# A Trainium2 mixer and 32-expert layer: the memory of the rows' sum holds two weight chunks once, and the last expert runs at an ordered place of 64 slots

**Trace summary.** One profiled execution on the slowest core, in us unless ns is written; L12 is line 12 of the kernel. 1 busy time (PEld: TensorE's weight loads), 2 busy tenths in 40 slices (PEclk: granted clock), 3 DMA queues, 4 the chain that ended last, 5 costly groups with the idle time before them and its releaser, 6 DMA issues.

```text
span 1739.2 us, 36172 instructions
## 1 busy us (share of the span) xinstructions
PE 1693.4 (97%) x15794; PEld 984.1 (57%) x15795; DVE 673.1 (39%) x1060; ACT 361.5 (21%) x643; POOL 71.3 (4%) x89
## 2 busy tenths in 40 slices
PE   9999999999999999999999999999999999999997
PEld 7887778898888885344444344343344343344344
DVE  4247355527333453334234333332332332332434
ACT  4244322227532231110101101011011011011011
POOL 1000000000000004100000000000000000000000
PEclk9999999999999999999999999999999999999999
DMA  5422164421232397899999999999999999999991
GB/s 191 134 73 73 37 200 121 121 79 38 98 107 96 136 355 285 332 399 383 398 405 401 400 408 394 407 408 392 405 409 395 406 405 396 404 404 393 404 372 60
DMA packets 97402, 492.37 MB, mean 283 GB/s; under 512 B 12592, under 2 KB 14832, under 8 KB 47648
## 3 DMA queue, kind: packets, MB, share of 16 engines
q1 hardware_dynamic: 92416, 479.42, 71.3%
q0 software_dynamic: 3776, 8.54, 1.7%
q10 hardware_dynamic: 1056, 2.16, 0.6%
HBM read 480.20 MB, written 8.96 MB: 281 GB/s over the span
## 4 chain that ended last, share of the span: by engine, by line
PE 41%; DMA 13%; SPq 6%; issue 1%; DVE 1%; ACT 0%; POOL 0%; DVEq 0%
PE psum L2023 23%; PE psum L2032 11%; DMA expert_chunk<-in_expert_w_down 6%; SPq L1779 5%; DMA expert_chunk<-in_expert_w_gate_up 3%; PE psum L1967 3%; DMA expert_chunk_late<-in_expert_w_down 3%; PE psum L1985 1%; SPq L1773 1%; PE psum L1996 1%; PE psum L2040 1%; PE psum L2016 1%; PE psum L2150 0%; PE psum L281 0%; SPq L1857 0%
## 5 line engine op out<-in xcount | busy, mean ns | idle before, releaser
L2023 PE MATMUL psum<-expert_chunk,rowsT 128*32 128x512 f32 x2896 | 330.9, 595 | 7.0 <-DMA expert_chunk<-in_expert_w_gate_up 6.7
L1978 DVE TENSOR_TENSOR added_rowsT<-added_rowsT,psum 128x512 f32<-128x512 f32 x240 | 148.8, 682 | 390.2 <-PE psum L1967 390.2
L2023 PE MATMUL psum<-expert_chunk_late,rowsT 128*32 128x512 f32 x2096 | 239.8, 595 | 5.4 <-DMA expert_chunk_late<-in_expert_w_gate_up 5.2
L327 DVE TENSOR_TENSOR chunk_lo<-chunk,chunk_hi 128x2048 fp32r<-128x2048 f32 x48 | 110.0, 2291 | 257.2 <-ACT chunk_hi L323 238.8
L2023 PEld LDWEIGHTS psum<-expert_chunk,rowsT 128*32 128x32 f32 x2896 | 86.5, 109 | 199.2 <-issue 175.3
L2032 PE MATMUL psum<-expert_chunk,activationsT 128*32 128x256 f32 x3360 | 190.6, 380 | 3.3 <-DMA expert_chunk<-in_expert_w_down 3.3
L2032 PEld LDWEIGHTS psum<-expert_chunk,activationsT 128*32 128x32 f32 x3360 | 110.3, 110 | 83.3 <-issue 22.2
L358 PE MATMUL psum<-xT_hi,chunk_hi 128*128 128x512 f32 x384 | 150.3, 391 | 4.3 <-DVE chunk_lo L327 1.7
L358 PE MATMUL psum<-xT_hi,chunk_lo 128*128 128x512 f32 x384 | 149.5, 389 | 0.0
L358 PE MATMUL psum<-xT_lo,chunk_hi 128*128 128x512 f32 x384 | 149.5, 389 | 0.0
L2023 PEld LDWEIGHTS psum<-expert_chunk_late,rowsT 128*32 128x32 f32 x2096 | 62.4, 109 | 146.4 <-issue 129.2
(11 more groups left out here) (307 smaller groups left out, 1704.3 us busy)
## 6 DMA issues: line engine op xcount, KB each, us to landing
expert_chunk<-in_expert_w_gate_up SPq DMA_DIRECT2D x152, 1024.0 KB
expert_chunk_late<-in_expert_w_gate_up SPq DMA_DIRECT2D x104, 1024.0 KB
expert_chunk<-in_expert_w_down SPq DMA_DIRECT2D x87, 1024.0 KB
expert_chunk_late<-in_expert_w_down SPq DMA_DIRECT2D x41, 1024.0 KB
chunk<-in_w_in SPq DMA_DIRECT2D x38, 1024.0 KB, 5.1
chunk<-in_w_branch_gla SPq DMA_DIRECT2D x4, 1024.0 KB, 5.1
chunk<-in_w_mix_out SPq DMA_DIRECT2D x4, 1024.0 KB, 5.1
gla_v<-in_x SPq DMA_DIRECT2D x4, 512.0 KB
```

Source lines behind the costliest of these rows:

```text
L327: dve.tensor_tensor(self.wlo[c][:], self.raw[c][:], self.whi[c][:].bitcast(F32), ALU.subtract).then_inc(self.lo_done[c], 1)
L1978: last = dve.tensor_tensor(to, to, sum_banks[p], ALU.add)
L2023: last = pe.matmul(bank[part_rows(p), :], x[:, k, part_rows(j)], w[:, p // 2, p % 2 * COLS:(p % 2 + 1) * COLS], start=False, stop=(k == KT ...
```

**Timings so far.**

| what | value |
|---|---|
| median of three runs | 1739.06 us |
| profiled execution, its span | 1741.1 us, 1739.2 us |
| TensorE busy | 1693.4 us, 97% |
| VectorE, ScalarE, GpSimd busy | 39%, 21%, 4% |
| mean granted TensorE clock | 0.996 of full speed |
| moved by DMA | 492 MB, of that 479 MB on SyncE's queue |
| expert stage | from 671 us to the end |

**Task.**

```
h = x + hybrid_mixer(rmsnorm(x))          # 512 tokens of 1024; the first 640 us or so of the span
hn = rmsnorm(h)
logits = hn @ router_w + router_b         # 32 experts, the top 4 of each token are taken
gates = softmax(top_4(logits))
for every expert e, on the tokens that chose it:
    z = hn_rows @ w_gate_up[e] + b_gate_up[e]        # 1024 -> 2048, gate and up interleaved
    gate, up = min(z[::2], 7), clip(z[1::2], -7, 7)
    act = (up + 1) * gate * sigmoid(1.702 * gate)
    y = act @ w_down[e] + b_down[e]                  # 1024 -> 1024
h = h + sum over the chosen experts of gates * y
out = rmsnorm(h)
```

**Change tried.**

1. `ORDERED` now holds places 2 to 31, so expert 31 is sorted too. The 15 places of 64 slots are `FEW_PLACES`: the even ones from 2 to 20, and 23, 25, 28, 30, 31. The sum of groups over all places is 81 as before.
2. The ring gets two more entries (`ONCE`), the two halves of `totalT`. They hold chunks 13 and 14 and nothing later. Chunks 15 to 27 wait for `used` of c - 15, chunks from 28 on again for c - 13 (`freed_by`).
3. The last expert's down chunks are multiplied in column tiles of 32 slots and 256 columns. The sums of the tokens' blocks lie in PSUM by parts of 256 columns (`sum_of`), two blocks in banks 4 to 7 and two in banks 0 to 3. The rows of place 30 no longer go through `sum_rows` and `add_rows`; they and those of place 31 are multiplied by `row_products` straight into the blocks' sums, in row tiles of 32. The turned one-hot matrix of the last expert, its copy and the separate weight go.

```
-ORDERED = slice(2, N_EXPERTS - 1)
+ORDERED = slice(2, N_EXPERTS)
+FEW_PLACES = (2, 4, 6, 8, 10, 12, 14, 16, 18, 20, 23, 25, 28, 30, 31)
+                    self.expert_ring += [self.totalT[:, u * HALF_KT:(u + 1) * HALF_KT, :].rearrange("p (a k) n -> p a (k n)", a=2) for u in range(self.ONCE)]
-    RING = 13
+    RING, ONCE = 13, 2
+    def slot_of(self, c):
+        return c if c < self.RING + self.ONCE else (c - self.ONCE) % self.RING
+    def freed_by(self, c):
+        return c - self.RING - (self.ONCE if c < 2 * self.RING + self.ONCE else 0)
...
         def last_down_chunk(pe, c, q):
             w = chunk_here(pe, c)
             for kk in range(2):
-                for m, bank in enumerate(last_banks):
-                    last = pe.matmul(bank[taken, :], as_act(xT)[:, q, kk, :], w[:, kk, m * COLS:(m + 1) * COLS],
+                for j, bank in enumerate(last_banks):
+                    for p in range(PARTS):
+                        last = pe.matmul(bank[part_rows(p), :], as_act(xT)[:, q, kk, part_rows(j)], w[:, kk, p * PIECE:(p + 1) * PIECE],
...
+        def row_products(pe, pair, groups, parts, closing=False):
+            for x in (y_hi, y_lo):
+                for at, tokens in groups:
+                    for b in (2 * pair, 2 * pair + 1):
+                        for p in parts:
+                            last = pe.matmul(sum_of(b)[:, p, :], tokens[part_rows(p), b * P:(b + 1) * P], x[part_rows(p), at],
+                                             start=False, stop=(closing and x is y_lo and at == groups[-1][0] and b % 2 == 1))
+            if closing:
+                last.then_inc(S["totals"], 2)
...
 sync, start of the expert stage:
+                self.load_gate_up(sp, self.body_chunk(0, 5), 1, 5)
+                sp.wait_ge(self.normed_stored, 16 * NB)
+                self.load_gate_up(sp, self.body_chunk(0, 6), 1, 6)
...
-                            sp.wait_ge(S["used"], c - RING + 1)
+                            sp.wait_ge(S["used"], self.freed_by(c) + 1)
...
                 for q in range(4):
                     last_down_chunk(pe, self.body_chunk(LAST, q), q)
                     if q == 0:
-                        sum_rows(pe, LAST - 1, 0, BEFORE[E])
...
+                        for b in range(2):
+                            bias_products(pe, b, range(PARTS))
+                            turned_total(pe, b, range(PARTS))
                     if q == 1:
-                        sum_rows(pe, LAST - 1, 1, 0)
...
+                        row_products(pe, 0, before_last, range(PARTS))
+                        for b in range(2, NB):
+                            bias_products(pe, b, high)
                     if q == 2:
-                        for b in range(3):
-                            bias_products(pe, b)
-                            turned_total(pe, b)
...
+                        for b in range(2, NB):
+                            turned_total(pe, b, high)
+                        row_products(pe, 1, before_last, high)
+                pe.wait_ge(S["last_hot"], 2)
+                pe.wait_ge(S["y_hi"], len(of_last))
+                pe.wait_ge(S["y_lo"], len(of_last))
+                row_products(pe, 0, of_last, range(PARTS), closing=True)
+                for b in range(2, NB):
+                    bias_products(pe, b, low)
+                for b in range(2, NB):
+                    turned_total(pe, b, low)
+                row_products(pe, 1, before_last, low)
+                row_products(pe, 1, of_last, range(PARTS), closing=True)
```

More of the change, by code:

```diff
@@ L49 @@
 FEW_SLOTS = 64
-ORDERED = slice(2, N_EXPERTS - 1)
+ORDERED = slice(2, N_EXPERTS)
+FEW_PLACES = (2, 4, 6, 8, 10, 12, 14, 16, 18, 20, 23, 25, 28, 30, 31)
 N_ORDERED = ORDERED.stop - ORDERED.start
-GROUPS_AT = tuple((FEW_SLOTS if p in range(ORDERED.start, ORDERED.stop) and (p - ORDERED.start) % 2 == 0 else FIRST_SLOTS) // 32
+GROUPS_AT = tuple((FEW_SLOTS if p in FEW_PLACES else FIRST_SLOTS) // 32
                   for p in range(N_EXPERTS))
@@ L270, in build @@
                     self.first_idle = N_EXPERTS * self.PER_BODY - self.RING
-                    self.total_sb = [self.expert_ring[(self.first_idle + b // 2) % self.RING][:, b % 2, :] for b in range(NB)]
+                    self.total_sb = [self.expert_ring[self.slot_of(self.first_idle + b // 2)][:, b % 2, :] for b in range(NB)]
                     with self.stage() as s:
@@ L1908, in experts @@
         further_sp, further_pool, further_act, further_dve, further_pe = self.further_blocks()
-        h_banks, last_banks = self.bank[0:3], self.bank[0:2]
+        h_banks, last_banks = self.bank[0:3], [b[:, 0:PIECE] for b in self.bank[0:GROUPS[E - 1]]]
         y_of = lambda j: self.bank[3 + j][:, 0:PIECE]
         part_rows = lambda p: slice(p * Q, (p + 1) * Q)
-        sums = [self.psum[:, n:n + 2, :] for n in (6, 4, 2, 0)]
+        sum_of = lambda b: self.psum[:, (4, 0)[b // 2]:(4, 0)[b // 2] + PARTS, b % 2 * PIECE:(b % 2 + 1) * PIECE]
         y_hi, y_lo = (x[:] for x in self.last_rows)
@@ L1928, in experts @@
         totalT, token_hot = self.totalT, self.token_hot
+        y_at = lambda j: slice(j * PIECE, (j + 1) * PIECE)
+        before_last = [(y_at(j), token_hot[:, j, :]) for j in range(GROUPS[E - 2])]
+        of_last = [(y_at(GROUPS[E - 2]), token_hot[:, GROUPS[E - 2], :]), (y_at(GROUPS[E - 2] + 1), third_hot[:, 0, :])]
         def rows_hi(act, e):
@@ L2120, in body_dve @@
                 pieces_take(dve, at, u)
-            else:
-                list_hot(dve, E - 1)
             if e:
@@ L2128, in body_dve @@
             swiglu(dve, e + 1, self.body_chunk(e, GU - 1))
+            if not more:
+                dve.wait_ge(S["pieces"], 2 * E)
+                for j, (_, tokens) in enumerate(of_last):
+                    dve.tensor_scalar(tokens, self.token_row[:], self.piece_token[(E - 1) % self.BUFFERS][:, j:j + 1], None,
+                                      ALU.is_equal).then_inc(S["last_hot"], 1)
         def further_experts(dve):
@@ L2263, in _ @@
                 act.wait_ge(S["used"], self.body_chunk(LAST, 3) + 1)
-                act.wait_ge(S["last_weight"], 1)
-                for m, bank in enumerate(last_banks):
-                    act.activation(y_hi[taken, m * COLS:(m + 1) * COLS], bank[taken, :], ACT.Copy,
-                                   scale=last_weight[taken, 0:1]).then_inc(S["y_hi"], 1)
+                act.wait_ge(S["pieces"], 2 * E)
+                act.wait_ge(S["rows_summed"], 2 * (LAST - 1))
+                for j, (bank, (at, _)) in enumerate(zip(last_banks, of_last)):
+                    act.activation(y_hi[:, at], bank, ACT.Copy,
+                                   scale=self.piece_weight[LAST % self.BUFFERS][:, j:j + 1]).then_inc(S["y_hi"], 1)
                 for b in range(NB):
@@ L2351, in _ @@
                 pe.wait_ge(S["gu"], 2 * E)
+                low, high = range(PARTS // 2), range(PARTS // 2, PARTS)
                 for q in range(4):
@@ L2354, in _ @@
                     if q == 0:
-                        sum_rows(pe, LAST - 1, 0, BEFORE[E])
-                    if q == 1:
-                        sum_rows(pe, LAST - 1, 1, 0)
-                        pe.wait_ge(S["hot"], 3)
-                        for b in range(NB):
-                            last = pe.transpose(self.bank[2][:, b * P:(b + 1) * P], hot[:, b, :].bitcast(F32), self.ident[:])
-                        last.then_inc(S["hot_turned"], 1)
-                    if q == 2:
-                        pe.wait_ge(S["weights_out"], 1)
-                        pe.wait_ge(S["total_added"], 8 * LAST)
-                        pe.wait_ge(S["hotT"], 1)
-                        for b in range(3):
-                            bias_products(pe, b)
-                            turned_total(pe, b)
@@ L2369, in _ @@
-                for b in range(3):
-                    hi_products(pe, b)
-                for b in range(3):
-                    lo_products(pe, b)
-                bias_products(pe, 3)
-                turned_total(pe, 3)
-                hi_products(pe, 3)
-                lo_products(pe, 3)
+                        pe.wait_ge(S["weights_out"], 1)
+                        pe.wait_ge(S["total_added"], 8 * (LAST - 1))
+                        pe.wait_ge(S["rows_lo"], BEFORE[LAST])
+                        pe.wait_ge(S["token_hot"], LAST)
```

69 lines of the change are left out of this document (27 added, 42 removed).

**Effect.** New time over old: 0.9932, so faster.

| | before | after |
|---|---|---|
| median, us (4 runs each, same chip) | 1738.96 (1737.35 to 1740.23) | 1727.82 (1726.56 to 1729.96) |
| profiled execution, its span, us | 1741.1, 1739.2 | 1729.96, 1728.1 |

The ratio is 0.9932, with a 95% interval of 0.992 to 0.9945: 11.1 us less by the medians. The forecast was 1730.7, 8.4 less. The sign was right and so was the range that was to hold 8 of 10 (1724.5 to 1735). The narrower range of the forecast itself ended at 1728, 0.2 us above the measured median, and the 8.4 lie outside the interval of the ratio (9.6 to 13.9 us). So some 2.9 us are to be explained.

What follows compares the result with a forecast made beforehand. Chunk arrival was taken to set the time from about body 13 to 29, TensorE the last 45 us. Place 31 and the new end (-8.0) plus slots (-0.4) took 1739.1 to 1730.7 us; range 1728 to 1734, 8 of 10: 1724.5 to 1735.

Steps and rivals of the forecast that it cites:

- slots: Two extra ring entries at the stage's start: last chunk arrives 0 to 0.8 us sooner, taken as 0.4.
- chunk 380 starts on arrival: First chunk of the last expert: TensorE would be there at 1690.0 us, before it lands at 1693.5.
- place 31 and last chunks: Last four down chunks: 1.72 us each instead of 3.43, plus work between them; chunk 383 ends at 1711.1 us.
- end of 383 to the third sum: After the last chunk: VectorE takes the third sum 8.4 us after chunk 383, before 5.9; gives back 2.6 us.
- row product of 256 columns: Products of the last two places' rows at the end: 0.045 us each, between bounds of 0.035 and 0.26.
- the 7.9 us saved: Body 30, with 64 slots at place 31: 6.9 us from gate/up chunks, about 1 from turns and wait; 4.4 count.
- the slow rival: Row products at the end do not run side by side: 10.9 or 27.5 us added, 1742 or 1758; chance 0.05.
- switches 0.5: Serial work after the last chunk: changes of the array's tiling take 0.5 of its 5.2 us.
- that moment stays: Stage start: chunk 28 waits for use of chunk 15 before and after, so its issue stays at 728.15 us.
- part 4: The two extra ring slots at the stage's start: 0.4 us less, as chunk 28's gate stays the same.
- the rival of the moving stall: Body 0, chunks 6 and 7: stall goes, up to 7 us won (0.06), or doubles, 7 lost (0.04).
- parts 1 and 2: 64 slots at place 31, 4.4 us counting; last four down chunks in column tiles; together chunk 383 ends 10.6 us earlier.

Runs made afterwards that it cites:

- e1: Kernel before with only the two extra ring slots added; 1741.07 us against 1741.23, ratio 0.9994.
- e5: Kernel after with VectorE's preparation of further places and experts moved behind body 2; 1727.97 us, ratio 0.9918.
- e6: e5 without the two extra ring slots; 1726.6 us, ratio 0.9916.
- e4: Kernel after with place 22 at 64 slots too, 16 such places in all; 1729.08 us, ratio 0.9926.
- e8: Kernel after with place 23 at 96 slots, leaving 14 places of 64; 1733.86 us, ratio 0.9958.
- e7: Kernel after with every product of the last expert's four down chunks done twice; 1736.06 us, ratio 0.9976.
- e3: Kernel after, unchanged, run again on the same chip as e2; 1730.33 us, ratio 0.9933.
- e2: Kernel after without the two extra ring slots (ring of 13 all along); 1733.88 us, ratio 0.9953.
- e10: Kernel before with VectorE's sorting of further places moved behind body 2; 1736.71 us against 1740.87, ratio 0.998.
- e9: e5 with half of the bias products and turned sums moved behind place 30's down chunks; 1723.83 us, ratio 0.9908.

**Why the prediction was right, and by how much it was off.**

| step | forecast | measured | source |
|---|---|---|---|
| chunk 28 issued, us | 728 | 725.4 | SyncE's rows |
| slots | -0.4 (0 to -0.8) | nothing to be told | e1, e5 against e6 |
| chunk 380 starts on arrival | yes, 1693 | yes, 1691.75 | its row, e4, e8 |
| place 31 and last chunks, from the start of 380 to the end of 383 | 17.6 us | 17.2 us | rows of the end |
| end of 383 to the third sum | 8.4 | 7.5 | rows of the end |
| row product of 256 columns | 0.045 | 0.036 in four row tiles, 0.072 in two | 32 from 1700.20 to 1701.35, 16 from 1705.86 to 1707.01 |
| third sum to the end | 11.7 | 11.7 | 1728.1 - 1716.4 |

**The mechanism held.** Arrival gates chunk 380, so only part of the 7.9 us saved ahead of it counts (e4, e8); behind it each microsecond of TensorE counts in full (e7); the wait for `y_lo` and the serial end give some of it back; the slots bring nothing because chunk 28 waits for the same chunk (e1, e6). The row products run side by side: the slow rival is out.

**What was off.** The forecast span was 1730.8, measured 1728.1. Of the 2.7 us, 0.9 lie behind chunk 383: the first 32 row products take 1.14 us (1710.54 to 1711.68) for a forecast of 1.5, and the "switches 0.5" are not to be seen, the rest of the serial step being bias 0.58, turns 1.88 and 48 products in 2.17 us, as forecast. 0.4 lie between chunks 380 and 383: what stands between 381 and 382 is 0.55 us shorter than forecast, what stands between 382 and 383 is 0.2 longer. There the one price of 0.045 was wrong in both directions. 32 products that go round all four row tiles cost 1.15 us, but 16 that use only two of them (the parts called `high`) cost 1.15 us as well, where the forecast had 0.75. The 48 came out right because the two errors cancel in them: 16 in two tiles and 32 in four make 2.3 by these prices.

The other 1.4 are the arrival of chunk 380, 1691.75 for a forecast of 1693.5 less 0.4. The step that failed there is "that moment stays" of part 4: chunk 28 waits for `used` of chunk 15 in both, but chunk 15 itself was used 2.7 us sooner, because body 0 ran otherwise. That it was only 2.7 is luck: in the other profiles chunk 28 goes out between 722.7 and 725.0 us, up to 5.4 us sooner than in the kernel before, and the half clock at the entry of the stage took a part of that back here. That chunk 380 follows chunk 28 is seen in the five profiles with the slots where it starts on arrival: 722.96 and 1690.03 us in e4, 723.03 and 1690.71 in e3, 723.61 and 1690.61 in e7, 724.44 and 1691.05 in e5, 725.42 and 1691.75 in the kernel after.

The stall that the forecast held for likely to stay (0.90 for no change) occurs in the one profile of the kernel before and in none of the other eleven. In its place all that keep the old order on VectorE show a wait for the gathered rows of place 2 (1.2 us in the kernel after, 2.5 in e1, 3.5 in e2, 2.4 in e3 and e8, 2.8 in e4, 1.4 in e7). The profile of before has no such wait: its gather was issued at 717.90 us, and TensorE, held up by the stall, came to these rows only at 733.20 us. The early issue is that of the lists: they were on VectorE at 708.83 us, 6.6 sooner than in the kernel after. In e3 the gather was issued at 723.44 and TensorE was ready for the rows at 728.15 (730.54 less the wait of 2.39). Its size differs from run to run, and e10 shows what it is worth, with the half clock that can follow it, in the kernel before: 4.2 us. So the rival of the moving stall (0.06 for its going) did come about in this profile, without its 7 us, since something else stood behind it. What caused the stall was not found; the kernel before was not profiled a second time.

**What stays open.** How much of the 11.1 us is body 0 and how much the change: the comparisons without the wait give 7.7 to 10.8 us for the change, forecast 8.4. The spread of these kernels, 2 to 11 us between the fastest and the slowest execution of one, doesn't allow more. No run has the place of 64 slots at the end without the narrow down products, or the other way round, so how the gain divides between parts 1 and 2 rests on the rows of the end alone.

**What to carry to other kernels.**

When the start of a stream of transfers is tied to the use of an early buffer, look at the waits around that use, even if they are small and the stage seems to have room: here 1 to 3.5 us at one gather, with VectorE busy on work that nobody wants yet, and the half clock behind it in some executions, were worth 4.2 us in the kernel before (e10), as much as a third of the whole change. In a stage that is bound by arrival, take work off until work and arrival meet and no further (e4 and e8 are the two sides), and put into its last waits what else would stand behind the last transfer (e9). And a gap that occurs in one profile only is no base for "as before": it can hide the wait that will show in its place. Profile the kernel before twice.

**What the runs showed of the hardware that was not expected.**

The granted clock falls to 0.50 after pauses that seem harmless, and the length of the pause alone does not tell when. In body 0 it fell behind 1.44 us (e7) and not behind 2.80 us (e4); the half clock then lasted some 3 to 7 us, and the 5.39 us of products behind it took 6.7 to 7.7. The same happens at the entry of the stage in the kernel after, behind 3.2 us of waiting at the barrier:

```profile
672.50:678.50 6.00, 6.00 (x27) 3.22 (x31) 0.65 (x1) 0.96 (x2) 3.82 (x5) 0.50 0.82 313
```

The kernel before waited 1.0 us there, and its clock stayed at 1.00 over the same stretch. At this place the shorter waits have no fall (0.95 to 1.41 us in the kernel before, e1, e3, e6 and e4) and the longer ones have one (1.50 us in e10 to 3.21 in the kernel after, seven profiles), an order that body 0 does not keep.

The wait for `y_lo` that the change adds can have a fall behind it too. In e6, behind its 1.60 us, the clock was at 0.50 from 1710 to 1712 us, and the turns, 1.95 us long in the kernel after, took 3.53:

```profile
1709.11 3.53 PE L2162 MATMUL psum<-identity_sb,added_rowsT 128*128 128x128 f32 x16
```

In the other eight profiles with that wait the turns kept their 1.95 us.

Products in row tiles of 32 with 256 columns cost 0.036 us each where 32 of them go round four row tiles, from the start of the first to that of the next operation, though each has its own load of weights, and 0.072 us where 16 use two of the tiles (1705.86 to 1707.01): half the tiles, half the products in the same time. The Trainium skill, "TensorEngine Tiling (Array Packing)", section Key Properties, says that a change of tiling mode drains the array; e9 puts the price at 0.2 us for there and back.
